# Two modulation blocks instead of three ahead of the first feed-forward block, and first transfers queued in order of need

### What does this kernel compute?

```python
mod = (jax.nn.silu(c) @ ada_w[l] + ada_b[l]).reshape(B, N_SUBLAYERS, 3, D_MODEL)
shift, scale, gate = mod[:, :, 0], mod[:, :, 1], mod[:, :, 2]

h = modulate(rms_norm(x, norm_g[l, 0]), shift[:, 0], scale[:, 0])   # h*(1+scale)+shift
x = x + 0.5 * gate[:, 0, None, :] * swiglu(h, ffn1_w_in[l], ffn1_w_out[l])
```

### What does the change do?

The gate's block 2 is no longer made ahead of the feed-forward block. Its eight units and the eight of block 3 are spread over bodies 0 to 4 as 4, 4, 3, 3 and 2 (before: 0, 2, 2, 2, 2), and block 2 is taken in bodies 3 and 4. The transfer of `x` now waits for modulation unit 3 instead of unit 1, the first two main units wait for modulation unit 7, and the next two for unit 11; before, they were queued at once. The squares of `x` and their sum over channels, and the reciprocal of the norm, move ahead of the last `take_block` and of the first `hi` and `lo`.

```diff
-Q_FFN = (3, 8)
+Q_FFN = (2, 8)
+EARLY_MACS = (4, 4, 3, 3, 2)
...
+FIRST_IN_LOOP = (3, 8)
+
+
+def early_macs(f):
+
+    if f == 0:
+        steps, counts = [(q, m) for q in (2, 3) for m in range(8)], EARLY_MACS
+    else:
+        steps, counts = [(Q_FFN[1], m) for m in range(8)], (0, 2, 2, 2, 2)
+    ends = [sum(counts[:j + 1]) for j in range(5)]
+    return [steps[e - c:e] for e, c in zip(ends, counts)]
...
-        part_ffn = ar(4 * T, 5, UNIT)
+        part_ffn = ar(4 * T, 6, UNIT)
...
-            sp.wait_ge(ada_landed[1], 16)
+            sp.wait_ge(ada_landed[3], 16)
             sp.dma_start(x_t[:, :, :].rearrange("p a t -> p (a t)"), params[:, N_PAR:N_PAR + DT * T])\
               .then_inc(sem("x_in"), 16)
             for s in range(RING):
+                if s % 2 == 0:
+                    sp.wait_ge(ada_landed[3], 32 + 8 * s)
                 sp.dma_start(ring[:, s, :], weights[s]).then_inc(landed[s], 16)
...
             nc_a.activation(sc[:, :], pc("c"), ACT.Silu).then_inc(sem("silu_c"), 1)
+            eng.wait_ge(sem("x_in"), 16)
+            squares(0)
             hi(U_FFN1)
             hi(U_FFN1 + 1)
-            eng.wait_ge(sem("x_in"), 16)
-            squares(0)
...
-                eng.wait_ge(sem("std"), n + 1)
-                link(v.reciprocal(rstd, std))
+                if n > 0:
+                    eng.wait_ge(sem("std"), n + 1)
+                    link(v.reciprocal(rstd, std))
...
                     if k == 3 and q > 0:
-                        take_block(q - 1, st[:, 2 * ((q - 1) % 2):, :])
+                        take_block(q - 1, st[:, 0:2, :])
+            eng.wait_ge(sem("x_in"), 16)
+            eng.wait_ge(sem("std"), 1)
+            link(v.reciprocal(rstd, std))
+            take_block(Q_FFN[0] - 1, st[:, 0:2, :])
             lo(U_FFN1)
             lo(U_FFN1 + 1)
-            take_block(Q_FFN[0] - 1, st[:, 2 * ((Q_FFN[0] - 1) % 2):, :])
             add_bias(0, Q_FFN[0])
             scale1_of(0)
-            eng.wait_ge(sem("x_in"), 16)
             stage(eng, ST["ada"])
...
-                q0 = Q_FFN[f]
+                q0 = FIRST_IN_LOOP[f]
+                early = early_macs(f)
 
                 def body(j, i=None, per=0):
...
+                    def macs(half):
+                        if j > 4:
+                            mac(q0 + t, 2 * k + half, sums, i)
+                        else:
+                            mine = early[j]
+                            for q, m in (mine[:len(mine) // 2], mine[len(mine) // 2:])[half]:
+                                mac(q, m, part_ffn[:, 5 if q < q0 else 0, :])
+
                     step(base + 2 + 3 * j, i, per)
-                    if j > 0:
-                        mac(q0 + t, 2 * k, sums, i)
+                    macs(0)
                     step(base + 3 + 3 * j, i, per)
                     mult(j + 1, i)
+                    if f == 0 and j in (3, 4):
+                        for r in (2 * j - 6, 2 * j - 5):
+                            take(q0 - 1, r, st[:, 2 * (r % 2) + (j + 1) % 2, T:2 * T])
 
                     def rest():
-                        if j > 0:
-                            mac(q0 + t, 2 * k + 1, sums, i)
+                        macs(1)
                         lower(j + 1, i)
                         step(base + 4 + 3 * j, i, per)
...
-                add_bias(q0, q0 + 5)
+                add_bias(Q_FFN[f], q0 + 5)
...
-            for q in range(Q_FFN[0]):
-                total(q, st[:, 2 * (q % 2):, :], reused=q >= 2)
+            total(0, st[:, 0:2, :], reused=False)
             eng.wait_ge(sem("zrow"), 1)
             squares(0)
+            eng.wait_ge(ada_diag, 4)
+            total(1, st[:, 0:2, :], reused=False)
             stage(eng, ST["ada"])
...
                 def body(j, i=None, per=0):
+                    if f == 0 and j in (3, 4):
+                        for r in (2 * j - 6, 2 * j - 5):
+                            piece(q0 - 1, r, st[:, 2 * (r % 2) + (j + 1) % 2, T:2 * T],
+                                  part_ffn[:, 5, r * T:(r + 1) * T])
```

### Where does the old version spend its time?

How to read it: one execution, slowest core, us unless ns; L and a number is a source line. 1 busy time by engine, 2 the same in 40 slices (tenths; PEclk the granted TensorE clock), 3 DMA queues, 4 the chain that set the end, 5 groups by cost and what they waited for, 6 DMA issues and landing times. The chain is left out here.

```text
span 3243.9 us, 61724 instructions
## 1 busy us (share of the span) xinstructions
PE 2971.0 (92%) x22464; PEld 2734.2 (84%) x22464; DVE 2335.7 (72%) x3735; ACT 1359.1 (42%) x1969; POOL 185.1 (6%) x204
## 2 busy tenths in 40 slices
PE   3999988979989868999999999998799999999998
PEld 2998985879979668999998878897799999978787
DVE  6777844457778666997888986644549978899765
ACT  1434532234344324554344445544345544434454
POOL 1012001200101100011000000000000200000000
PEclk7999986989989779999999999998899999999999
DMA  7884540037859435444444445543245444445454
GB/s 271 273 276 165 176 136 1 1 108 261 277 175 336 179 136 202 155 161 158 161 161 155 165 157 192 194 156 115 97 134 173 158 159 162 162 149 167 159 193 142
DMA packets 149584, 547.97 MB, mean 169 GB/s; under 512 B 16608, under 2 KB 16736, under 8 KB 149088
## 3 DMA queue, kind: packets, MB, share of 16 engines
q1 hardware_dynamic: 124704, 454.29, 41.5%
q0 software_dynamic: 24336, 89.14, 8.1%
q10 hardware_dynamic: 432, 2.97, 0.2%
HBM read 545.29 MB, written 1.05 MB: 168 GB/s over the span
## 5 line engine op out<-in xcount | busy, mean ns | idle before, releaser
L738 DVE TENSOR_TENSOR w_lo<-ring,w_hi 128x1024 fp32r<-128x1024 f32 x864 | 1088.2, 1261 | 568.3 <-ACT w_hi L394 561.6
L394 ACT ACTIVATE w_hi<-ring 128x1024 fp32r<-128x1024 f32 x864 | 910.7, 1055 | 1036.8 <-PE st L1476 845.7
L1472 PE MATMUL st<-h_hi,w_hi 128*128 128x256 f32 x3952 | 987.9, 287 | 6.4 <-ACT arena L667 3.5
L1473 PE MATMUL st<-h_lo,w_hi 128*128 128x256 f32 x3952 | 971.9, 284 | 0.0
L1472 PEld LDWEIGHTS st<-h_hi,w_hi 128*128 128x128 f32 x3952 | 759.3, 192 | 13.8 <-issue 9.1
L1473 PEld LDWEIGHTS st<-h_lo,w_hi 128*128 128x128 f32 x3952 | 760.3, 192 | 1.0
L1476 PE MATMUL st<-h_hi,w_lo 128*128 128x256 f32 x3952 | 560.0, 284 | 24.1 <-DVE w_lo L738 23.4
L1476 PEld LDWEIGHTS st<-h_hi,w_lo 128*128 128x128 f32 x3952 | 510.7, 192 | 31.9 <-DVE w_lo L738 31.5
L1909 PE MATMUL acc<-w_hi,act_hi 128*128 128x512 f32 x1016 | 323.2, 400 | 3.9 <-DVE act_lo L1289 3.9
L1909 PE MATMUL acc<-w_hi,act_lo 128*128 128x512 f32 x1016 | 316.0, 392 | 0.0
L700 ACT ACTIVATE act_hi<-arena 128x256 fp32r (+1 forms) x256 | 106.6, 418 | 411.2 <-PE acc L1915 403.0
(11 more groups left out here) (284 smaller groups left out, 3314.5 us busy)
## 6 DMA issues: line engine op xcount, KB each, us to landing
ring<-weights SPq DMA_DIRECT2D x864, 512.0 KB, 3.3
arena<-ada_weights POOLq DMA_DIRECT2D x168, 512.0 KB, 5.4
arena<-const ACTq DMA_DIRECT2D x1, 2112.0 KB, 8.8
x_t<-params SPq DMA_DIRECT2D x1, 1024.0 KB, 9.4
out<-arena POOLq DMA_DIRECT2D x1, 1024.0 KB, 4.2
k<-const ACTq DMA_DIRECT2D x1, 473.0 KB, 4.8
arena<-smallw ACTq DMA_DIRECT2D x1, 320.0 KB, 10.5
par<-params SPq DMA_DIRECT2D x1, 198.5 KB, 4.6
```

The source lines that it names most:

```text
L394: nc_a.activation(w_hi[:, u % 2, :], ring[:, u % RING, :], ACT.Copy).then_inc(hi_ready, 1)
L738: v.tensor_tensor(w_lo[:, u % 2, :], ring[:, u % RING, :], w_hi[:, u % 2, :], ALU.subtract)\
L1472: mm(dst(t), w, hi_t(t), start=start, stop=False, skip_group_check=True)
L1473: mm(dst(t), w, lo_t(t), start=False, stop=False, skip_group_check=True)
```

### How fast was the old version?

| what | value |
|---|---|
| time, median of 3 runs | 3245.34 us |
| time of the profiled execution | 3245.56 us |
| its span in the trace | 3243.9 us |
| mean granted TensorE clock | 0.944 |
| PE busy | 2971.0 us (92%) |
| DVE busy | 2335.7 us (72%) |
| ACT busy | 1359.1 us (42%) |
| POOL busy | 185.1 us (6%) |

### Faster or slower?

The edit hardly moved the run time (-0.26%).

The changed kernel takes 3235.27 us, the median of 9 runs (3234.09 to 3241.59), against 3244.48 us of the kernel before in 9 runs beside it: 9.2 us less, a ratio of 0.9974 with a 95% interval of 0.9965 to 0.9983. The profiled execution was the slowest of the nine, 3241.59 us with a span of 3239.9, so its whole span shows only 4 us of the gain. Where the time goes is read stage by stage.

A forecast was written before the change was run, and what follows sets the result against it. VectorE's macs and transfers bound the stretch ahead of the first feed-forward block, TensorE the block itself. 23 us won at the first matmul less 8 given back made 15 us faster: 3230 us, 8 times in 10 between 3222 and 3239.

The forecast's parts named there:

- First matmul 23 us earlier: Ahead of the first feed-forward block: sixteenth mac ends at about 38 us, first matmul at about 49 instead of 72.10.
- What follows the last mac: Between last mac and first matmul: 11 us instead of 12.6, as the 1.75 us reciprocal runs beside the ones-matmuls.
- The forecast's byte counts: Transfers: about 11.9 MB or 33 us ahead of the block; 17.9 MB or 49 us against 42 us of matmuls.
- Eight us given back in the bodies: Bodies 0 to 4: some 7 us lost to VectorE's pace, plus 1 us for tight transfers.
- VectorE's pace in the single bodies: Bodies 0, 1, 3 and 4: VectorE's pace replaces 8.4 us of matmuls (about 10.2 in bodies 0 and 1); some 7 us lost.
- adds up bodies one by one: Bodies 0 to 4: compares VectorE's work with 72 matmuls per body; bodies 0, 1, 3 and 4 lose some 7 us together.
- Net 23 - 8 = 15 us: Whole kernel: 23 us won at the first matmul less 8 given back makes 15 us faster, 3230 us.
- The strongest case against: Bodies 0 to 4: units land every 2.6 us, VectorE needs about 67 us instead of 42; time 3247 us.

### Why was the prediction right in its direction, and where it missed?

**The main cause.** The kernel is 9.2 us faster (3235.27 for 3244.48) because the gate's eight macs left the part ahead of the feed-forward block, where nothing overlaps: the first matmul starts at 51.45 us instead of 72.10. With the new order of the transfers and the early squares alone, and the gate's block back ahead, the kernel took 1.0008 times the time before (0.9999 to 1.0018); with the gate's block put off and the old order of the transfers, 0.9982 (0.9972 to 0.9991). The ledger is 20.65 us won ahead of the block, 8.4 given back in it, 3.6 lost far behind it, together 8.7 us less by the traces. Between the block's end and the second feed-forward block the time was 442.6 and 446.3 us in two traces of the kernel before and 447.3 and 447.1 in two of the changed kernel. Seven traces of variants of the two lie between 442.6 and 447.3, so nothing is put down to the change there; two traces of each can't exclude a small cost.

**First matmul 23 us earlier: right in kind, too large by 2.3 us.** The forecast let the sixteenth mac, the last one ahead of the block, end at 38 us, by the bytes ahead of it at 364 GB/s; it ended at 40.66. The transfers ran at 324 and 337 GB/s from 10 to 30 us. VectorE waited for units for 4.92 us and then, up to 28.89 us, for 2.53; from there six macs and four takes filled 11.8 us without a further wait for a transfer. What follows the last mac was foreseen at 11 us and took 10.8. The forecast's byte counts were also a little low, as they took a unit of 512 KB, which is 0.524 MB, for 0.50 or 0.51 MB: it is 12.2 MB or 34 us, not 11.9 and 33, ahead of the block, and 18.7 MB or 51 us, not 17.9 and 49, in the five bodies.

**Eight us given back in the bodies: right in size, only partly right in cause.** The stretch from the first matmul to the gate grew from 210.6 to 219.1 us, and to 218.2 in a second trace. The forecast put 7 of the 8 down to VectorE's pace in the single bodies, the loop's passes of 72 matmuls, and 1 to the transfers. In bodies 0 to 2 either one was enough for most of the loss: with seven of the gate's eight macs cut to 32 columns 2.0 us of the 2.7 to 3.5 remained, with its transfers cut so 2.5, with both 0.85. The larger part, 4.4 to 5.5 us, came later, and the step that missed it is the one that adds up bodies one by one, so that the total came out is in part luck. Behind body 4 comes a ones-matmul of TensorE that needs the last mac of the next modulation block, and the loop's other matmuls came only behind it (110.02 and 110.67 us). Body 4 holds two macs of that block in both kernels, but in the changed one VectorE did the last of them behind two takes of the gate, which filled 1.77 us. TensorE stood still for 2.94 us, for 1.17 in the kernel before, and then had half its clock (0.50 granted from 110 to 115 us). With the gate's takes cut to 8 of 128 columns, beside its macs and transfers, they filled 0.77 us and the wait was 1.94. With the sixteen macs spread over the five bodies as 4, 4, 4, 4, 0 in place of 4, 4, 3, 3, 2 the wait and the half clock were gone, the stretch fell to 213.9 us, and the kernel took 0.9961 times the time before (0.9947 to 0.9976).

**Net 23 - 8 = 15 us: the step that failed.** It took everything behind the block as unchanged. Of the 6.3 us between 15 and the ledger's 8.7, 2.3 were missed at the first matmul, 0.4 in the block and 3.6 here. The part from the second feed-forward block's norm to the final norm took 2507.7 us before and 2511.3 after, over the same operations. Near 1298 us VectorE pauses 0.36 us longer between two takes, and from there on three stretches of TensorE are granted 0.66, 0.66 and 0.54 of the clock instead of 0.83, 0.83 and 0.63. The kernel before, given only a 0.36 us operation at that place, showed the same clocks and 2511.2 us. In the times of that kernel the cost is not clear of noise (1.0007, 0.9998 to 1.0017). Why VectorE pauses there in the changed kernel stays open. The take waits for TensorE's ones-matmuls, which had ended by 1295.04 us, and for VectorE's own operation just before, as it does in the kernel before. Such a pause is no novelty of the change: the kernel before has one between two takes at 52.30 and 53.25 us, 0.95 apart for 0.52, in both of its traces.

**The strongest case against: it did not happen.** It had the modulation units landing only every 2.6 us in the bodies, all 23 us going back. The macs waited 1.1 us for transfers in all five bodies, at 365 GB/s, and 0.3 in the second trace. Its price was too high as well: 67 us adds the landing of 16 units (42 us) and VectorE's other work, while the trace has both at once, the transfers at 365 GB/s beside VectorE at 84 or 85%. The Trainium skill, "DMA: Bandwidth & Descriptors", section "Issuing engines are not separate DMA queues", says that transfers issued by different engines share the same 16 DMA engines. The trace agrees: from 60 to 100 us SyncE's queue moved 6.45 MB of the main stream and GpSimd's 7.88 MB of modulation units, and the share of the 16 engines was 1.00 at 365 and 367 GB/s.

### What carries over to other kernels?

Work that the first consumer doesn't need is worth moving behind its start; what it gives back is read from the engine that takes it, and also from the engine behind that one, at the first place where it waits for the moved work's last piece. Spread such work so that its last piece is done well ahead of that place: here three macs moved one body forward won back 5.1 us in the trace. What stands ahead of that piece on its engine counts too: two takes of 1.77 us lengthened the wait by 1.77 us. A change of a few us at the start should be judged by stretches of the trace, since a shift of 0.36 us elsewhere moved the end by 3.6 us.

### What was not expected of the hardware?

A 0.36 us shift on VectorE, at a place where nothing waits long, lengthened TensorE's time at 1.2 GHz 400 to 950 us later, in the same way in every trace that had the shift: the tail took 2510.9 to 2511.3 us in nine such traces and 2507.6 and 2507.7 in the two without. The second traces also show that a kernel's granted clock differs between executions: 0.944 and 0.942 in the mean for the kernel before, with 442.6 and 446.3 us from the gate to the second feed-forward block. The Trainium skill, "TensorE: Matmul & The Clock Gate", section "Part 1: The HAM clock gate (the "warmup" mystery)", says that how many matmuls run at the low clock differs between runs of one kernel. The traces agree for the part ahead of the second feed-forward block; behind it the tail came out within 0.2 us in both traces of each kernel.
